# Turning the rotary parts: once for all keys, and from a projection with swapped columns for the queries

## The diff under test

The per-head rope steps go. The shared key part is scaled by its gain, multiplied by `rot` once on PE, and turned once on DVE in `lat[64:96, 5]`, in one new step ("rope",) that stands right behind the norm of the query latents and ahead of the value projections; the raw values are kept in `lat[0:32, 5]` for the squares. A head's key norm then needs two DVE instructions: the turned part times `rs` (32 rows) and the plain part times gain and `rs` (64 rows). For the queries the projection has 128 columns in place of 96: the last 32 repeat the rotary columns with their halves swapped, laid out by three DMAs instead of one. ACT copies these 32 rows to `rtmp`; a new DVE step turn(h) multiplies them by a sine table and the rest by a cosine table (both scaled once by the gains), and adds. prep_mla has five parts in place of seven, so head 0 has three fillers ahead of its scores in place of five, and every later filler moves two places down the list.

```diff
@@ pre_q
-        tile("uq", h, QL, QKD)
+        tile("uq", h, QL, P)
@@ build_schedule
     STEPS.append(("norm", "ql"))
+    STEPS.append(("rope",))
     L = load("uv", 0, KVL * 512)
@@ prep_mla
-        yield lambda: STEPS.append(("sq", f"k{h}"))
+        yield lambda: (STEPS.append(("sq", f"k{h}")), STEPS.append(("turn", h)))
         yield lambda: STEPS.append(("norm", f"q{h}"))
         yield lambda: STEPS.append(("norm", f"k{h}"))
-        yield lambda: STEPS.append(("rope", h, 0))
-        yield lambda: STEPS.append(("rope", h, 1))
@@ SyncE, weights
+                if kind == "uq":
+                    w = ring[:, L % NW, 0:n].rearrange("p (k m) -> p k m", m=P)
+                    rows = t_in[kind][i].rearrange("p (k m) -> p k m", m=QKD)
+                    for m0, m1, c in ((0, 0, QKD), (QKD, NOPE + HALF, HALF), (QKD + HALF, NOPE, HALF)):
+                        sp.dma_start(w[:, :, m0:m0 + c], rows[:, :, m1:m1 + c]).then_inc(s_w[L % NW], 16)
+                    return
@@ SyncE, behind the memory input
+                    sp.wait_ge(s_par, 16)
+                    for p0, p1 in ((NOPE, NOPE + HALF), (NOPE + HALF, NOPE)):
+                        sp.dma_start(col("bf", 0, p0, p0 + HALF),
+                                     t_in["cols"][p1:p1 + HALF, COLS["qh"]:COLS["qh"] + 1],
+                                     allow_slow_non_contiguous=True).then_inc(s_swap, 16)
@@ TensorE
-                    last = run(QL, QKD, lambda k: lat[:, k, :])
+                    last = run(QL, P, lambda k: lat[:, k, :])
-            def rope(h, which):
-                i = auxi[("rope", h, which)]
+            def rope():
+                i = auxi["rope"]
                 need_aux(i)
-                pe.wait_ge(s_norm, norm_no[f"{'qk'[which]}{h}"])
-                src = (qm1, km1)[which]
-                mm(ax[i % 2][0:QKD, :], rot[0:QKD, 0:QKD], src[0:QKD, h % 2, :], start=True, stop=True)\
-                    .then_inc(s_aux, 1)
+                pe.wait_ge(s_kpe, 1)
+                mm(ax[i % 2][0:QKD, :], rot[0:QKD, 0:QKD], lat[0:QKD, 5, :], start=True, stop=True).then_inc(s_aux, 1)
@@ TensorE, S
-                        pe.wait_ge(s_rope, rope_no[(a, 1)])
+                        pe.wait_ge(s_norm, norm_no[f"k{a}"])
@@ ScalarE, evac
                 elif kind == "kpe":
-                    nc.scalar.copy(lat[NOPE:QKD, 5, :], ps[NOPE:QKD, :]).then_inc(s_evac, 1)
+                    nc.scalar.copy(lat[0:QKD, 5, :], ps[0:QKD, :]).then_inc(s_rc, 1)
+                    chain[0] += 1
+                    act.wait_ge(s_rc, chain[0])
+                    nc.scalar.copy(lat[0:ROPE, 5, :], ps[NOPE:QKD, :]).then_inc(s_evac, 1)
                 elif kind == "uq":
-                    nc.scalar.copy(qm1[0:QKD, i % 2, :], ps[0:QKD, :]).then_inc(s_evac, 1)
+                    nc.scalar.copy(qm1[0:QKD, i % 2, :], ps[0:QKD, :])
+                    if i:
+                        act.wait_ge(s_turn, i)
+                    else:
+                        act.wait_ge(s_rope, 1)
+                    nc.scalar.copy(rtmp[NOPE:QKD, :], ps[QKD:P, :]).then_inc(s_evac, 1)
@@ VectorE, norm
+                    elif key[0] == "q":
+                        q = qm1[:, int(key[1:]) % 2, :]
+                        dve.wait_ge(s_turn, int(key[1:]) + 1)
+                        V.tensor_tensor(q[NOPE:QKD, :], q[NOPE:QKD, :], rs[NOPE:QKD, :], ALU.mult)
+                        dst = src = q[0:NOPE, :]
+                        g, r = col("qh", 0, 0, NOPE), rs[0:NOPE, :]
                     else:
-                        dst = src = (qm1 if key[0] == "q" else km1)[0:QKD, int(key[1:]) % 2, :]
-                        g = col(key[0] + "h", 0, 0, QKD)
+                        k_ = km1[:, int(key[1:]) % 2, :]
+                        V.tensor_tensor(k_[NOPE:QKD, :], lat[NOPE:QKD, 5, :], rs[NOPE:QKD, :], ALU.mult)
+                        dst = src = k_[0:NOPE, :]
+                        g, r = col("kh", 0, 0, NOPE), rs[0:NOPE, :]
@@ VectorE, rope and turn
+                dve.wait_ge(s_swap, 32)
+                half, both = col("bf", 0, NOPE, NOPE + HALF), col("bf", 0, NOPE, QKD)
+                link(V.tensor_scalar(half, half, -1.0, None, ALU.mult))
+                link(V.tensor_scalar(both, both, QKD ** -0.5, None, ALU.mult))
+                dve.wait_ge(s_evac, ev(pi[("kpe", 0)]))
+                V.tensor_scalar(x, x, col("kh", 0, NOPE, QKD), None, ALU.mult).then_inc(s_kpe, 1)
                 dve.wait_ge(s_tab, 2)
                 dve.wait_ge(s_aux, i + 1)
                 V.tensor_tensor(rtmp[R, :], ax[i % 2][R, :], sinT[R, :], ALU.mult).then_inc(s_auxfree[i % 2], 1)
                 link(V.tensor_tensor(x, x, cosT[R, :], ALU.mult))
-                end(V.tensor_tensor(x, x, rtmp[R, :], ALU.add), s_rope, "s_rope")
+                link(V.tensor_scalar(cosT[R, :], cosT[R, :], col("qh", 0, NOPE, QKD), None, ALU.mult))
+                link(V.tensor_scalar(sinT[R, :], sinT[R, :], col("bf", 0, NOPE, QKD), None, ALU.mult))
+                dve.wait_ge(s_auxfree[i % 2], i // 2 + 1)
+                V.tensor_tensor(x, x, rtmp[R, :], ALU.add).then_inc(s_rope, 1)
+                dve.wait_ge(s_rope, 1)
+            def turn(h):
+                R = slice(NOPE, QKD)
+                x = qm1[R, h % 2, :]
+                dve.wait_ge(s_evac, ev(pi[("uq", h)]))
+                link(V.tensor_tensor(rtmp[R, :], rtmp[R, :], sinT[R, :], ALU.mult))
+                dve.wait_ge(s_sq, sq0[f"q{h}"] + 1)
+                link(V.tensor_tensor(x, x, cosT[R, :], ALU.mult))
+                V.tensor_tensor(x, x, rtmp[R, :], ALU.add).then_inc(s_turn, 1)
```

More of the change, by code:

```diff
@@ L594, in program @@
         s_tab = sem("rope_tables_done")
-        s_rope = sem("rope_steps_done")
+        s_kpe = sem("rotary_key_part_scaled")
+        s_rope = sem("rotary_key_part_turned")
+        s_turn = sem("rotary_query_parts_turned")
+        s_swap = sem("swapped_gain_loaded")
         s_S = sem("score_rows_done")
@@ L675, in program @@
             elif s[0] == "rope":
-                auxi[("rope",) + s[1:]] = n
+                auxi["rope"] = n
                 n += 1
@@ L695, in program @@
         pv_no = {s[1:]: i + 1 for i, s in enumerate(x for x in STEPS if x[0] == "PV")}
-        rope_no = {s[1:]: i + 1 for i, s in enumerate(x for x in STEPS if x[0] == "rope")}
+        arrives, n = [], [0] * NW
+        for L, (kind, _, _) in enumerate(LOADS):
+            n[L % NW] += 48 if kind == "uq" else 16
+            arrives.append(n[L % NW])
         O_no = {s[1]: i + 1 for i, s in enumerate(x for x in STEPS if x[0] == "O")}
@@ L1054, in proj @@
                     for L in loads:
-                        pe.wait_ge(s_w[L % NW], 16 * (L // NW + 1))
+                        pe.wait_ge(s_w[L % NW], arrives[L])
                 ps = pj[n % 2]
@@ L1251, in _ @@
                 elif s[0] == "rope":
-                    rope(s[1], s[2])
+                    rope()
                 elif s[0] == "S":
@@ L1394, in evac @@
                 elif kind == "kpe":
-                    nc.scalar.copy(lat[NOPE:QKD, 5, :], ps[NOPE:QKD, :]).then_inc(s_evac, 1)
+                    nc.scalar.copy(lat[0:QKD, 5, :], ps[0:QKD, :]).then_inc(s_rc, 1)
+                    chain[0] += 1
+                    act.wait_ge(s_rc, chain[0])
+                    nc.scalar.copy(lat[0:ROPE, 5, :], ps[NOPE:QKD, :]).then_inc(s_evac, 1)
                 elif kind == "uq":
-                    nc.scalar.copy(qm1[0:QKD, i % 2, :], ps[0:QKD, :]).then_inc(s_evac, 1)
+                    nc.scalar.copy(qm1[0:QKD, i % 2, :], ps[0:QKD, :])
[4 more added lines that the diff above has]
+                    nc.scalar.copy(rtmp[NOPE:QKD, :], ps[QKD:P, :]).then_inc(s_evac, 1)
                     if i == 0:
                         act.wait_ge(s_evac, ev(pi[("kpe", 0)]))
-                    nc.scalar.copy(km1[NOPE:QKD, i % 2, :], lat[NOPE:QKD, 5, :])
+                    nc.scalar.copy(km1[NOPE:QKD, i % 2, :], lat[0:ROPE, 5, :])
                 elif kind == "uk":
@@ L1433, in high_weights @@
                 L = loads[0]
-                act.wait_ge(s_w[L % NW], 16 * (L // NW + 1))
+                act.wait_ge(s_w[L % NW], arrives[L])
                 if came_before[UNITS[u]] is not None:
@@ L1806, in angles, with rope @@
                     V.tensor_scalar(dst, dst, 3.1415925, -3.1415925, ALU.min, ALU.max).then_inc(s_cos, 1)
-            def rope(h, which):
-                i = auxi[("rope", h, which)]
+            def rope():
+                i = auxi["rope"]
                 R = slice(NOPE, QKD)
-                x = (qm1, km1)[which][R, h % 2, :]
+                x = lat[R, 5, :]
+                dve.wait_ge(s_swap, 32)
[4 more added lines that the diff above has]
+                V.tensor_scalar(x, x, col("kh", 0, NOPE, QKD), None, ALU.mult).then_inc(s_kpe, 1)
                 dve.wait_ge(s_tab, 2)
@@ L1904, in _ @@
                 elif s[0] == "rope":
-                    rope(s[1], s[2])
+                    rope()
```

(2 more changed lines are left out.)

## What the kernel has to compute

```python
q = (rmsnorm(q_lat, q_norm_g) @ w_uq).reshape(B, S, N_HEADS_MLA, QK_HEAD_DIM)
kv = (rmsnorm(kv_lat, kv_norm_g) @ w_ukv).reshape(B, S, N_HEADS_MLA, QK_NOPE_DIM + V_HEAD_DIM)
k_nope, v = split_cols(kv, (QK_NOPE_DIM, V_HEAD_DIM))
k_rope = jnp.broadcast_to(k_pe[:, :, None, :], (B, S, N_HEADS_MLA, QK_ROPE_DIM))
k = jnp.concatenate([k_nope, k_rope], axis=-1)
q = rope_tail(rmsnorm(q, q_head_g), cos, sin)
k = rope_tail(rmsnorm(k, k_head_g), cos, sin)
o_attn = blocked_bidirectional_attention(q, k, v) * jax.nn.silu(g_attn)

def rope_tail(t, cos, sin):
    t_nope, t1, t2 = split_cols(t, (QK_NOPE_DIM, QK_ROPE_DIM // 2, QK_ROPE_DIM // 2))
    return jnp.concatenate([t_nope, t1 * cos - t2 * sin, t2 * cos + t1 * sin], axis=-1)
```

## Baseline

| what | value |
|---|---|
| median of 3 runs | 2505.38 us |
| lowest, highest | 2491.53, 2505.89 us |
| profiled execution, its own time | 2494.51 us |
| its span | 2492.7 us |
| granted TensorE clock over the span | 0.961 |
| PE busy, DVE busy, ACT busy, POOL busy | 92%, 52%, 36%, 46% |
| the 8 heads of the latent attention | about 85 to 412 us |

### Profiler output for the unedited kernel

One profiled execution on the slowest core, in us unless ns is written; L12 is line 12 of the kernel. 1 busy time (PEld: TensorE's weight loads), 2 busy tenths in 40 slices (PEclk: granted clock), 3 DMA queues, 4 the chain that ended last, 5 costly groups with the idle time before them and its releaser, 6 DMA issues.

```text
span 2492.7 us, 29797 instructions
## 1 busy us (share of the span) xinstructions
PE 2299.1 (92%) x9712; PEld 1782.5 (72%) x9712; DVE 1298.5 (52%) x2403; ACT 901.4 (36%) x1419; POOL 1155.0 (46%) x817
## 2 busy tenths in 40 slices
PE   7999999999999999975687599999999999999998
PEld 5666565787766767764465488888888788888887
DVE  4355433136423563774364366622222498888887
ACT  3554543336434443322121133322222333333333
POOL 3332121244432223376553658888820365555553
PEclk9999999999999999997797799999999999999999
DMA  6554233325321112211233166666643699999997
GB/s 212 190 192 136 70 88 106 93 89 183 118 76 52 43 43 68 85 60 43 74 113 101 52 151 147 145 145 146 132 112 106 224 340 346 349 353 354 356 354 251
DMA packets 208210, 392.32 MB, mean 157 GB/s; under 512 B 56160, under 2 KB 131936, under 8 KB 207872
## 3 DMA queue, kind: packets, MB, share of 16 engines
q1 hardware_dynamic: 151296, 323.89, 39.6%
q0 software_dynamic: 56832, 67.45, 10.6%
HBM read 330.21 MB, written 61.01 MB: 157 GB/s over the span
## 4 chain that ended last, share of the span: by engine, by line
PE 64%; another core or an unknown queue 4%; issue 3%; DVE 2%; ACT 1%; DMA 1%; POOL 0%; DVEq 0%; SPq 0%; ACTq 0%; POOLq 0%
PE bank L1291 27%; PE bank L1302 20%; PE bank L1077 10%; PE bank L1099 2%; PE bank L1234 1%; PE bank L1205 1%; PE bank L1218 1%; PE bank L1270 1%; DVE low L1750 0%; DVE h_low L1772 0%; DMA hidden_of_last_block<-staged 0%; PE bank L1280 0%; ACT staged L1344 0%; DMA tail<-hidden_of_last_block,low 0%
## 5 line engine op out<-in xcount | busy, mean ns | idle before, releaser
L1291 PE MATMUL bank<-h_high,u_tiles_split 128*128 128x512 f32 x2048 | 646.4, 396 | 58.3 <-issue 56.2
L928 POOL TENSOR_TENSOR u_split<-blocks,u_split 128x1024 fp32r<-128x1024 f32 (+1 forms) x115 | 282.6, 2457 | 704.4 <-ACT u_split L1437 673.4
L1077 PE MATMUL bank<-h_high,u_split 128*128 128x512 f32 (+1 forms) x1712 | 566.1, 405 | 19.1 <-DVE h_low L1772 17.4
L1302 PE MATMUL bank<-v_split,a_split 128*128 128x512 f32 x2286 | 520.2, 390 | 3.3 <-DVE a_split L2062 3.3
L1291 PEld LDWEIGHTS bank<-h_high,u_tiles_split 128*128 128x128 f32 x2048 | 391.9, 191 | 147.5 <-issue 63.0
L1302 PEld LDWEIGHTS bank<-v_split,a_split 128*128 128x128 f32 x2286 | 430.2, 188 | 93.4 <-DVE v_split L2059 4.1
L1291 PE MATMUL bank<-h_low,u_tiles_split 128*128 128x512 f32 x1024 | 404.7, 395 | 18.7 <-issue 18.6
L1920 DVE TENSOR_TENSOR u_tiles_split<-tail,u_tiles_split 128x1024 fp32r<-128x1024 f32 x128 | 156.6, 1226 | 481.3 <-ACT u_tiles_split L1609 466.9
L1077 PEld LDWEIGHTS bank<-h_high,u_split 128*128 128x128 f32 (+1 forms) x1712 | 324.5, 190 | 107.0 <-issue 20.4
L961 POOL DMA_INDIRECT gates<-low x192 | 313.0, 1630 | 86.0 <-issue 58.2
L1077 PE MATMUL bank<-h_low,u_split 128*128 128x512 f32 (+1 forms) x728 | 288.7, 397 | 0.0
(11 more groups left out here) (201 smaller groups left out, 2477.0 us busy)
## 6 DMA issues: line engine op xcount, KB each, us to landing
tail<-in_uT SPq DMA_DIRECT2D x128, 512.0 KB
tail<-in_v SPq DMA_DIRECT2D x128, 512.0 KB
gates<-blocks SPq DMA_DIRECT2D x32, 768.0 KB, 5.7
tail<-gates SPq DMA_DIRECT2D x128, 192.0 KB
kept_hidden<-tail SPq DMA_DIRECT2D x96, 192.0 KB
tail<-kept_hidden SPq DMA_DIRECT2D x96, 192.0 KB
blocks<-in_r SPq DMA_DIRECT2D x24, 512.0 KB, 4.0
blocks<-in_conv SPq DMA_DIRECT2D x16, 512.0 KB, 4.2
```

What stands on the lines that cost most here:

```text
L928: nc.gpsimd.tensor_tensor(flat(u, 1)[:, 0:n], ring[:, loads[0] % NW, 0:n], flat(u, 0)[:, 0:n].bitcast(F32), ALU.subtract).then_inc(s_wlo, 1)
L1077: last = mm(ps[0:m, :], flat(u, part)[:, k * m:(k + 1) * m], x, start=(k == 0 and j == 0), stop=(k == nk - 1 and j == 2))
L1291: last = mm(bank[slot % 2][:, :], U4[:, slot, w, k, :], x[:, k, :], start=(k == 0 and x is hh and w == 0), stop=(k == KD - 1 and w == 1))
L1302: done = mm(bank[2 + 2 * tb + dh][:, :], A2[:, slot, wa, tb * P:(tb + 1) * P], V2[slot // 2][:, slot % 2, wv, dh * T:(dh + 1) * T], start= ...
```

## Expected

TensorE, busy 92% of the span, was taken as the bound. Fifteen rotations less (-12.9 us) against copy, waits, table loads and clock summed to +3.6 us; put on a four-run mean of 2499.3, this gave 2503 us, range 2487 to 2514.

## On the chip

About level: a run takes 0.44% more time than it did.

The changed kernel takes 2506.1 us as the median of 36 runs, the kernel before 2495.7 us in 36 runs. The ratio is 1.0044, with a 95% interval of 1.0034 to 1.0053: the change costs 8 to 13 us, where the sum of my forecast was +3.6 us. The measured loss is three times that sum.

A forecast was written before the change was run, and what follows sets the result against it.

The forecast's parts named there:

- longer copy of the key part: ACT copies the key part twice, 0.58 us more plus about 0.1 us for the semaphore, without slack: +0.7 us.
- wait at the new rotation: Ahead of the value projections, PE idles until the latent norm and key part scaling are done on DVE: +4.6 us.
- wait at head 0's scores: With two fillers fewer ahead of the scores, PE idles for the key norm: +5.2 us, lower bound 3.1.
- table loads in slot B: Heads 0 to 2: Silu filler forces an Exp table load before the fourth score matmul's exponential; three PE waits, +3.7 us.
- clock: Half clock behind the 4.6 and 5.2 us waits, 1.6 us each, none behind the 1.25 us waits: +3.3 us.
- the POOL collision: Head 0's key norm on DVE meets POOL's weight split and ends near 117.4, not 115.3; wait 5.2 us instead of 3.1.
- What leaves PE: Sixteen multiplications by `rot` become one, 0.86 us each: -12.9 us; the 128-column query projection priced at nothing.
- Small terms: Extra ACT copies, DVE turns and moved fillers cost nothing; the memory heads' 2.69 us slot B wait shrinks: -1.0 us (-1.9 to +1).
- The criterion that I offered with it: PE's start at the memory heads: before 405 us, waits overdrawn; after 425, look at the query loads' time to landing.
- the first (waits smaller): Rival: key norm escapes POOL, table loads hide, second idle keeps its clock; -3.9 us, 2495; chance 0.27.
- the second (waits swallowed): Rival: earlier waits, above all 2.37 us at 97.91 and its clock loss, swallow the new ones; -10 us, 2489; chance 0.08.
- The third: Rival: split query loads in small pieces outlast the head hiding them; +28 us, 2531, at 0.4 us a packet; chance 0.04.

The follow-up runs named there:

- d1: The kernel before with all sixteen rope steps left out and the fillers in their places; ratio 0.9986 to the kernel before, -3.5 us.
- a4: a3 with the last transposes of each head moved ahead of the filler; ratio 0.9956 to the kernel before, -11 us.
- b4: The kernel before with only the last transposes of each head moved ahead of the filler and rotations; ratio 0.9997 to the kernel before, -1 us.
- a2: The changed kernel with two empty parts added to a head's preparation, so every filler has its old place; ratio 1.0002 to the kernel before, 0 us.
- c1: The changed kernel with query weights laid out with 128 columns beforehand, one DMA replacing three; ratio 1.0045 to the kernel before, +11 us.
- a1: The changed kernel with the single rotation moved behind the four value projections; ratio 1.0035 to the kernel before, +9 us.
- a3: The changed kernel with the rotation behind the value projections and every filler in its old place; ratio 0.9981 to the kernel before, -5 us.

## Review

### Why the prediction was wrong, step by step

The ledger of the head stage, in us:

| step | forecast | after |
|---|---|---|
| fifteen rotations less | -12.9 | -12.2 (0.81 us each, by d1) |
| longer copy of the key part | +0.7 | +0.5 |
| wait at the new rotation | +4.6 | +4.6 |
| wait at head 0's squares | as before | -0.1 |
| wait at head 0's scores | +5.2 | +5.0 |
| table loads in slot B | +3.7 | +3.5 |
| clock | +3.3 | +2.3 |
| memory norms, with the waits at the value products of heads 3 and 4 | -1.0 | +3.1 |
| waits before the last value product of five other heads | not seen | +4.1 |
| sum | +3.6 | +10.8 |

That the sum meets the +10.8 of the trace to the tenth is luck, since the start of the stage alone moves by more.

**What was right.** The four terms that I read from the timeline as "when does PE arrive, when is its input there" (copy, rotation, scores, table loads) came out within 0.3 us each, the POOL collision among them. The price of a rotation was 0.05 us too high. The 0.1 us that I added to the copy for the semaphore had no row behind it: the wait behind the copy grew from 0.47 to 0.96 us, by less than the copy's 0.58 us. The additional copy of ScalarE per head is hidden, as I had it: the first value product of each head waits 0.24 us before and after. The table load costs its 1.28 us and no drain; here is slot B of head 0 in the kernel after, ScalarE and then PE:

```profile
157.85 0.60 ACT L1358 ACTIVATE blocks<-bank 128x512 f32<-128x512 f32 x1 [5.37 <-PE bank L1093]
...
158.35 1.04 ACT L1459 CAST u_split<-blocks 128x1024 fp32r<-128x1024 f32 x1
...
159.43 1.28 ACT L1354 ACT_TABLE_LOAD   x1
...
160.72 0.69 ACT L1358 ACTIVATE blocks<-bank,low 128x512 f32<-128x512 f32 x1
...
161.56 1.13 PE L1219 MATMUL bank<-blocks 96*128 96x512 f32 x2 [1.16 <-ACT blocks L1358]
```

The exponential starts 0.01 us after the load ends, and PE waits 1.16 us. With the 2.66 us per switch of the Trainium skill ("ScalarE: Activation LUTs", "What ACT_TABLE_LOAD costs") and 0.1 us of slack, the wait would have been an estimated 2.6 us three times; the trace decides against it.

**The clock: a near sum from other parts.** The clock in the kernel after behind its two long waits, and in the kernel before:

```profile
80.00:88.00 8.00, 5.48 (x9) 2.33 (x10) 5.19 (x11) 0.96 (x2) 0.00 (x0) 0.79 0.12 44
...
120.00:128.00 8.00, 5.65 (x9) 2.53 (x9) 4.72 (x6) 1.56 (x4) 3.49 (x3) 0.57 0.38 143
...
96.00:104.00 8.00, 6.09 (x18) 4.39 (x19) 0.75 (x1) 4.86 (x7) 2.92 (x2) 0.79 0.71 243
```

The first lost 8 x 0.21 = 1.7 us, as forecast. The second lost 3.4 us, twice the size that I had given it; 1.1 us of this (a clock of 0.53 from 120.00 to 122.35) fell into PE's wait, which leaves 2.3 us. And the 1.7 us that the kernel before lost behind its 2.37 us are gone, which I had not counted as coming back. So +2.3 us against my +3.3: two losses behind two waits was right, their sizes and what they were set against were not.

**The step that failed: "What leaves PE".** It put down the whole PE time of the rotations as gained, and the waits that this opens at nothing; they are 4.1 us. I priced a rotation by the PE time that it takes and never asked what it covered in its own place. I asked that for the two ends of a head's preparation and not for the middle. ScalarE and PE of the kernel after, at the last transposes of head 0:

```profile
149.17 0.58 ACT L1405 COPY blocks<-bank 128x512 f32<-128x512 f32 x1 [2.90 <-PE bank L1093]
...
149.65 1.05 ACT L1459 CAST u_split<-blocks 128x1024 fp32r<-128x1024 f32 x1
...
150.60 0.59 ACT L1550 COPY blocks<-bank 128x512 f32<-128x512 f32 x1
...
148.97 0.27 PE L1232 MATMUL bank<-low,blocks 128*128 128x128 f32 x1
...
151.24 1.12 PE L1248 MATMUL bank<-blocks 128*128 128x512 f32 x2 [0.81 <-ACT blocks L1550]
```

The filler ends just before 148.97. ScalarE then evacuates it (149.17), splits the next weights (149.65), and only then copies the transposed tile (150.60); the last value product starts at 151.24 after 0.81 us of idle. In the kernel before, the two rotations stood between filler and transposes:

```profile
149.47 0.58 ACT L1391 COPY blocks<-bank 128x512 f32<-128x512 f32 x1 [2.29 <-PE bank L1077]
...
151.62 0.58 ACT L1528 COPY blocks<-bank 128x512 f32<-128x512 f32 x1 [0.63 <-PE bank L1218]
...
149.70 1.45 PE L1170 MATMUL bank<-blocks,low 96*96 96x512 f32 x3
...
151.42 1.96 PE L1234 MATMUL bank<-blocks 128*128 128x512 f32 x4
```

(The record at 149.70 holds the second half of the first rotation and the second rotation.) ScalarE was through with both before the transposes were done and idled 0.63 us. The rotations were the cover, and 1.7 us of rotations a head turned into 0.81 us of waiting: 5 heads x 0.81 = 4.1 us, the sixth being in the memory heads' sum. d1 shows the waits without the rest of the change; a4, in which they go when ScalarE copies ahead of the filler's work, and b4, in which the same move brings nothing, show that ScalarE's queue is the cause.

**The second miss: "Small terms", the memory norms.** I took one wait of 2.69 us and let it shrink, for the filler that takes its place has no weight split before it. It did shrink, to 1.13 us. But the norms and splits moved into three other places. PE in heads 3 and 4 of the kernel after:

```profile
271.64 1.10 PE L1159 MATMUL bank<-blocks,low 128*128 128x512 f32 x2 [1.48 <-ACT blocks L1358]
...
285.81 1.12 PE L1219 MATMUL bank<-blocks 96*128 96x512 f32 x2 [1.13 <-ACT blocks L1358]
...
302.81 1.13 PE L1248 MATMUL bank<-blocks 128*128 128x512 f32 x2 [2.22 <-ACT blocks L1550]
```

The wait of 2.22 us stands behind two weight splits that ScalarE now does between the query's evacuation and the first copy of transposes; the one of 1.48 us behind a square. All waits of heads 2 to 4 that have to do with the memory fillers went from 4.1 to 7.2 us. a2 divides this: with the fillers back 0.8 of the 3.1 us go. The other 2.4 stay; 0.8 of them are the sixth wait before a last value product. In d1 this stretch has 1.3 us more than before, so that much comes with the removal of the rotations alone; which part of the change brings the remaining 1.1 us is open. I had given bounds of -1.9 and +1 from a single row; moving eight fillers two places is eight places to look at.

**A slip that cost nothing.** I wrote that PE would reach the memory heads at 416. It came there at 411.1, for with two fillers behind that point my own sum gives 404; at the real loss it is 411. The criterion that I offered with it would have called the waits rightly drawn for a wrong reason.

The rivals: the first (waits smaller) and the second (waits swallowed) are out, for each wait that I had drawn appeared in full; of the second only its clock loss of 1.6 us at 97.91 did go. The third is out by c1. That the change stays within 1% (I gave it 0.94) held: 0.44%.

### What to carry to other kernels

Before work is taken off the busiest engine, ask of each piece what the other engines do while it runs, in the middle of the loop as well as at its edges. Here sixteen rotations of 12.9 us on TensorE had covered 5.3 us of other engines' queues (d1). What else ate up the gain was the place of the new rotation (5.7 us, a1) and a list shorter by two entries, which moved every filler behind it (11.4 us, a2). When a list sets the order on all engines, remove entries by leaving their places empty first, measure, and only then close the gaps. Then look at what the freed engine waits for now: four edits of a few lines, made after the change, turned +11 us into -19 us.

### What the runs showed of the hardware

- The clock falls behind some waits and not behind others of the same size. After 2.69 us of idle at the same place of the program it stayed at 1.00 in the kernel before, b4, d1 and a2 and was 0.79 over 16 us in a3 and a4; after 2.2 to 2.4 us at head 0's squares it fell in the kernel before, d1 and b7 and not in the others. After 4.6 and 5.0 us it fell every time. Taken where PE worked, one loss costs 1.7 us behind the 4.58 us, 1.6 to 1.7 us behind the 2.37 us, 2.3 to 2.5 us behind the 4.96 us and 2.9 to 3.0 us in a3 and a4, as much as the waits themselves. What decides between two equal waits is open.
- The stage that makes the hidden values, the same code in all kernels, took 795 us in the profile of the kernel after (1170 to 1965), 797 before, 806 in a1 and 808 in a3. This scatter of up to 13 us is larger than the effects studied, so single executions could be compared only up to the end of the head stage, and whole kernels only over many runs.
- The DVE operation L1780 (inputs and output in SBUF), started half a microsecond after a POOL operation of 2.67 us, took 2.73 us in place of 0.75 and ended half a microsecond after it, as the row of before in the same place had said. The 0.75 us are of an operation of the same line in the kernel before that had started 0.23 us ahead of POOL's. No run takes the POOL operation away, so the collision is read from the times and not shown by an experiment.
